# Order of work, tanh buffers, first loads and last block of a decoder block on eight cores

## The diff under test

The order strings of all five engines are new. Among the last nine conv gate units of TensorE ("Vpccpcccctcctcmmm" before) now stands the first merge unit ("Vpccccmcctcctcmmm", with the last "p" moved ahead of it). Four tanh buffers are added at the addresses of the four exponential buffers pT; a tanh that uses one waits for the last products with v. The weights of the first three merge units are loaded earlier in GpSimd's order. The bank of the last transposes and of several units is another. The first tile and its weights are loaded in five parts of 2, 2, 2, 1 and 1 chunks instead of four of 2. On VectorE the copy of v block 8 stands ahead of both items that wait for the small loads ("q2v8v6u", before "2q6v8vu"); the copy of block 10 still stands behind item "8". The last output block is computed in two halves of 512 columns, each with its own residual sum and square sum, and on VectorE its variance items stand ahead of its centring passes instead of behind them.

```diff
 FB = 3
+
+PARTS = ((0, 2), (2, 4), (4, 6), (6, 7), (7, 8))
 NTH = 4
 NSGA = 4
 NSL = 6
...
 ORDER = {
     "pe": (
-        "iiiiiiiiiiiiiiiiiiiiivvvvqkgiiiiiiiiiiiiiiiiiiiiivvvvqkgbabaqkvvvvbaRqkvvvvbababababababababababababasCsspgssppqsspCpsspkpsspkpsspCpsspkpssp"
-        "spCpsspgsspppsspppssptspskpsspMpsspqpssppqsptspspsVpsspqpssppCsptsppsgsppsspqsspCpsspkpssptpspgssppsCpsskpsspkpsspCpspgpsspptspskpssMpsspqps"
-        "sppgpspsptspsVpsspqpsspqppssCpsstppgsspppqsspCsspkpsstppgssppsCpsskpsspkpsspCpspgpsspptspskpssMpsspqpssppgpspsptspsVpsspqpsspqppssCpsstppgsp"
-        "spcsspppssCpsscpsspstppsgpsspCsppcpsspcspsppCsspgpsspptspscpssppMspcspspgsspptspcVpccpcccctcctcmmmmmmmmmmoommoommmmmmoommoommmmmmmoommmoommm"
-        "mmoommmmmoo"),
+        "iiiiiiiiiiiiiiiiiiiiiiiiiiiivvvgvqkiiiiiiiiiiiiiiiviiviivviiqkgbabaqkvvvvbaRqvkvvvbbbaaaabbbabaababaabbababasCsspgssppqspsCsspppksspkpssCpss"
+        "pppskpspsCpssgsppsppsspsppspstpskpsspMsppqsspppsqsppstspsVspqsppppssCsppstspgpspsspqsspCpssppkssptpsgpspspspCsskpssppkpssCsppgsppstspskppssM"
+        "ppssqppspsgpssppptssVpssqpsppspqpssCsptspsgpppsqpsspCsspkssptppgssppspCspkpssskppssCspgpsppstppssksspMppsspspqspsgpsppptspsVssppsqpsqppssCps"
+        "tpsspgsspcppspspsCsspcpsspstppsgsspCpsppcsspcspspppCspsgssppptsscpspppsMspcpspsgspspptspcVpccccmcctcctcmmmmmmmmmoommoommmmmomommoommmmmmmoom"
+        "mmoommmmomommmmmohh"    ),
     "act": (
-        "vvkgvvkgbbkvvbklvvbbbbbbbbbbbbbeeeSgeeeeeeSkeekeeSeekeeeoooeeSgeeoooeeeeeekeeMeeeoooeeeeeeeLReoooeeeyeegeeyyeeySeeSkeeegeeeoooeeSkeekeoooeeS"
-        "geeeekeeMeeeoooegeeeeeeLoooeeReeyeeygeeyySeeeeSkeegeeeoooeeSkeekeoooeeSgeeeekeeMeeeoooegeeeeeeLoooeeReeyeegeyeyeceeeySSeeceeeegoooeeeScoooee"
-        "ceeeeSgeeeeceooMoeeceegeeeLRcyoooyccyccycccccGGGGGGGGGGGGGGGGGGGGQQNNGGGGQQNNGGGGGGGGGGGGQQNNGGGGQQNNGGGGGGGGGGGGGGQQNGGNGGGGQQNGGNGGGGGGGGQ"
-        "QNGGNGGGGGGGGQZQZ"),
+        "vvgkvvkgbbkvvbklvbbvbbbbbbbbbbbeeegeeeeSSeekeekeeSeeekeeoooeeSeogooeeeeeeekeeMeeeoooeeeeeeLeRoooeeeyeegeeeyeeySeeykeSeegeeeooSoeekeekoeooeeS"
+        "geeeekeeMeeoooeegeeeeLeeoooeeReeyeegyeeyeeyeeSkeSegeeeoooeSkeeekeoooeegSeeeekeMeeeeoooegeeeeeLeooeoeReeyeeyegeyeceeeySSeeceeeegoooeeeceoooec"
+        "eeSeSegeeeeceoooMeeceegeeeLRcoyoyocycccccycccGGGGGGGGGGGGGGGGGGGGQQNNGGGGQQNNGGGGGGGGGGGGQQNNGGGGQGQNGNGGGGGGGGGGGGQGQNGGGGGNQGQGNGNGGGGGGGQ"
+        "QNGGGNGGGGGGGQPZPZ"    ),
     "dve": (
-        "01vvqgvvqguu2q6v8vu34q7vvu5uuuuuuuuuuuuygqyyyrlodgsmrlofFdTsmfFMCCCqCqrloTdVsmfqFyrloTdAUsmgfFqAUAyUAUTgyrlodsmfyFrlodgTsmfFMCCCqCrlogdTsVmf"
-        "FqrloqdysTAUmfgFAUAqUAUyTgyrlodsmfyFrlodgTsmfFMCCCqCrlogdTsVmfFqrloqdyTAUsmgfAUAUFcyAUcTgrloydsmcfFrlocdysmfgFTcMrloCCcdCCgsTmfFVcAUrloAccdU"
-        "AcTsmcUfFcTAUccccwWwWwWwWwWwWwWwWwWwWRijRhijhGDwWGDwWRijRhijhGDwWGDwWwWwWwWwWRijRhijhGDwWGDwWRijRhijhGDwWGDwWwWwWwWwWwWRijRhijhwWwWwWRijRhij"
-        "hwWwWwWwWwWRijRhijhHwWwWHwWwWwWRnzzijRnzijzEE"),
+        "01vvqgvvqguuq2v8v6u34q7vvuuuuu5uuuuuuuuygqyyyrlodgsmrlofFdTsmfCFqMCCqrloTdVsCqmfFyrloTdAsmgUqfFyAAUUATUgyrlodsmyrfFlogdTsmfqCMFrClogdTsVmfFq"
+        "CCrloqdyATUsmgfFAqAUyAUUTgyrlodsmfyFrlogdTsmfCFMCqCCrlogdTsmVqfFqrlodyATUsmgfAAFcyUUAcTUgrloydsmcrofclFdysmgfTFcrCClocMCdgCsTmVfcFArUAlcAodc"
+        "cUTcsmUcfcFcTAccUwwWwWWWwWwwwWwWwWWwRiWRjhijGhwDGWWwDRijRihjhGwWGDwWDWwWwwWwRiWjRhijGhDWwGDwRWijRhijGhDwWwGDwWwWwWwWWwRiWRjhijhwwWwWWRRijijh"
+        "hwWWwwWwWWRwijRihjhHWwHwwWWwWwWRnizjezenijzzEE"    ),
     "pool": (
-        "xxxxxxxxxxxxxxxxxxxx1xxxxYYYYoxQpoQpoQpSSSoYSQpYYoQpYoQpxoQpoSQSSYpSYYoQpYoQpoQpoSSSQSYpcYcoYQpcocQxYxpcocQpSSScoxcQcSpcccxxxxxxxxxxxmxxxxcc"
-        "mccmmmmmmmmrrmmrrmmmmmmrrmmrrmmmmmmmrrGmDmmGDrrGmDmmGmDmrrmDmDmmmrZrZ"),
+        "xxxxxxxxxxxxxxxxxxxxxxxx1xxxYYYoQxpoYQpoQpSSYoQpSSYYoQpYoQpoxQpoSSQSpYSYYoQpYoQpoQpoSQSYpSSYccoQYpcocQYxpcxocQpxxxSScSSocQcpcccxxxxxxmxxxxxm"
+        "xmcmxmmcmccmmmrrrrmmmmmmmmrrmrrmmmmmmmmrrGmDmmGDrrGmmDmGDmrmrmDmmmmDrZrZ"    ),
     "sp": (
-        "12uuuuuuuuuuuuuuuunxxxxxssxxssxxssxxssxxssxxssxssssss"),
+        "12uuuuuuuuuuuuuuuuxnxxsxxsssxxsxxxxsssxxsssxxxsssssss"    ),
 }
 
-UNIT_BANKS = "45674567456745674567456745674567456745674567333333333333333333333333333333333333333333334536734567"
-TH_SLOTS = "0123012301230123012300123123010231230012132301230123130231023120"
-GATE_SLOTS = "0123203120312031"
+UNIT_BANKS = "47653467456745676567456745674547454645675347333333333333333333333333333333333333333333334567644766"
+TR_BANKS = "3333333333333554"
+TH_SLOTS = "3330101211213021301013121123001021301312010121010254026147204531"
+GATE_SLOTS = "1023132021301032"
...
-    pe = {"i": [("init", t, k, bank) for t in range(2) for k in range(3) for bank in (4, 5, 6, 7, 1, 2, 3)],
+    pe = {"i": [("init", t, k, bank) for t in range(2) for k in range(4 - t) for bank in (4, 5, 6, 7, 1, 2, 3)],
           "q": unit("q", q), "k": unit("k", k), "g": unit("ga", ga), "v": unit("v", range(NTB)), "b": unit("b", mt), "a": unit("a", mt),
           "c": unit("gc", gates["pe"]), "C": each("conv", tc), "M": each("mean", range(4)), "V": each("var", range(4)), "R": [("rows",)],
           "s": each("scores", range(len(STEPS))), "p": each("pv", range(len(STEPS))), "t": each("tr", TILES), "m": each("mg", merge_units()),
-          "o": each("out", range(NTB))}
+          "o": each("out", range(NTB - 1)), "h": [("outh", b, 0), ("outh", b, 1)]}
...
-    loads = [x for k in range(4) for x in (("x0", k), ("wv", k), ("wh0", k))] + [("x1", k) for k in range(4)]
+    loads = [x for k in range(len(PARTS)) for x in (("x0", k), ("wv", k), ("wh0", k))] + [("x1", k) for k in range(4)]
...
+            elif kind == "tr":
+                banks = [int(next(given_tr))]
+            elif kind in ("conv", "mean", "var"):
...
+    pt_off = A.p
     pT = [A.alloc("pT", [128, 2, 512], BF16) for _ in range(4)]
+
+    th += [A.alloc_at("th", [128, 512], F32, pt_off + 2048 * i) for i in range(4)]
...
-            q.wait_ge("wv%d" % k if b > 3 else "whp%d" % k, 16)
+            for i in (k,) if t == 0 else (3, 4) if k == 3 else (k,):
+                q.wait_ge("wv%d" % i if b > 3 else "whp%d" % i, 16)
             what = ("v", 4 * t + b - 4) if b > 3 else ({1: "q", 2: "k", 3: "ga"}[b], 0, t)
             left, right = unit_sides(*what)
-            for c in (2 * k, 2 * k + 1):
+            for c in range(*PARTS[k]) if t == 0 else (2 * k, 2 * k + 1):
...
+        def out_half(k, hf):
+            ti, r = k // 4, k % 4
+            bank = plan.bank["outh", k, hf]
+            wait_emptied(("outh", k, hf))
+            for c in range(KC):
+                q.wait_ge("mt", no["mt", ti, 256 * (r // 2), c])
+                q.wait_ge("wo%d" % c, 16)
+                ins = e.matmul(ps[bank][:, :], mergedT[ti % 2][:, c, r * 128:(r + 1) * 128], wout[:, c, hf * 512:(hf + 1) * 512],
+                               start=(c == 0), stop=(c == KC - 1))
+            ins.then_inc(signals["outh"], 1)
...
+            if plan.th[key] >= NTH:
+                q.wait_ge("pv", len(STEPS) - 3 + plan.th[key] - NTH)
             e.activation(out=th_of(*key), in_=bank, func=AF.Tanh, **more).then_inc(signals[kind], 1)
...
+            elif kind == "sqrh":
+                k, i = a
+                half = slice(512 * i, 512 * i + 512)
+                q.wait_ge("residh", i + 1)
+                q.wait_ge("sqr", no["sqr", k - 2])
+                e.activation(out=junk[k % 2][:, half], in_=hres[k % NSL][:, half], func=AF.Square, scale=D ** -0.5,
+                             accum_out=bst[k % NSL][:, 2 + i:3 + i]).then_inc(signals["sqrh"], 1)
...
+            elif kind == "residh":
+                k, i = a
+                sl = k % NSL
+                half = slice(512 * i, 512 * i + 512)
+                q.wait_ge("outh", i + 1)
+                q.wait_ge("xres%d" % (k % NXR), 16 * (k // NXR + 1))
+                q.wait_ge("y%d" % sl, 16 * (k // NSL))
+                e.scalar_tensor_tensor(out=hres[sl][:, half], in0=xres[k % NXR][:, half], scalar=ALPHA, in1=ps[plan.bank["outh", k, i]][:, :],
+                                       op0=ALU.mult, op1=ALU.add, accum_out=bst[sl][:, i:i + 1]).then_inc(signals["residh"], 1)
+            elif kind == "st1" and a[0] == NTB - 1:
+
+                k, = a
+                sl = k % NSL
+                q.wait_ge("neg", no["neg", k])
+                q.wait_ge("sqrh", 1)
+                e.scalar_tensor_tensor(out=bst[sl][:, 4:5], in0=nmr[sl][:, 1:2], scalar=nmr[sl][:, 1:2], in1=bst[sl][:, 2:3],
+                                       op0=ALU.mult, op1=ALU.subtract).then_inc(signals["st1"], 1)
+            elif kind == "st2" and a[0] == NTB - 1:
+                k, = a
+                sl = k % NSL
+                q.wait_ge("st1", no["st1", k])
+                q.wait_ge("sqrh", 2)
+                e.scalar_tensor_tensor(out=bst[sl][:, 5:6], in0=bst[sl][:, 3:4], scalar=LN_EPS, in1=bst[sl][:, 4:5],
+                                       op0=ALU.add, op1=ALU.subtract).then_inc(signals["st2"], 1)
             elif kind == "st1":
```

(58 more changed lines are left out.)

## The computation

```python
proj = h @ w_in[l]                                   # (S, 5632), S = 2048, D_MODEL = 1024
q, k, v, g_attn, glu, g_conv, gates = jnp.split(proj, SPLITS, axis=-1)
o = diff_attention(q, k, v, lam, rel_bias)           # 4 heads, causal, T5 bias, softmax1 - lam * softmax2
o = rms_norm(o, subln_w[l]) * (1.0 - lambda_init)
y_attn = (o.reshape(B, S, ATTN_WIDTH) * jax.nn.silu(g_attn)) @ w_attn_proj[l]
a, bgate = jnp.split(glu, 2, axis=-1)
u = causal_depthwise_conv(a * jax.nn.sigmoid(bgate), conv_w[l], conv_b[l])
u = layer_norm(u, conv_ln_g[l], conv_ln_b[l])
u = jax.nn.silu(u) * jax.nn.silu(g_conv)
y_conv = u @ w_conv_proj[l] + b_conv_proj[l]
gate_attn, gate_conv = jnp.split(gates, 2, axis=-1)
merged = jax.nn.sigmoid(gate_attn) * y_attn + jax.nn.sigmoid(gate_conv) * y_conv
h = layer_norm(DEEPNORM_ALPHA * h + merged @ w_out[l], post_ln_g[l], post_ln_b[l])
```

## Baseline

| what | value |
|---|---|
| time, median of 3 runs | 650.56 us (649.62 to 651.17) |
| the profiled execution's own time | 649.61 us |
| its span, slowest core (all cores 644.7 to 648.1) | 648.1 us |
| TensorE matmul busy | 593.0 us, 92% |
| VectorE / ScalarE / GpSimd busy | 298.9 / 305.3 / 214.7 us |
| moved by DMA | 48.27 MB, mean 74 GB/s |
| mean granted TensorE clock, by core | 0.981 to 0.990 |

### One profiled run, no edit

How to read it: one execution, slowest core, us unless ns; L and a number is a source line. 1 busy time by engine, 2 the same in 40 slices (tenths; PEclk the granted TensorE clock), 3 DMA queues, 4 the chain that set the end, 5 groups by cost and what they waited for, 6 DMA issues and landing times.

```text
span 648.1 us, 12391 instructions; the slowest of 8 cores (644.7 to 648.1 us)
## 1 busy us (share of the span) xinstructions
PE 593.0 (92%) x4223; PEld 310.2 (48%) x4282; DVE 298.9 (46%) x524; ACT 305.3 (47%) x462; POOL 214.7 (33%) x214
## 2 busy tenths in 40 slices
PE   3896999999999999899988986899999999999993
PEld 1342444454555555455544542344444444467771
DVE  1123321213666356635563676722266336634366
ACT  0221111367788778777886655322244233324442
POOL 8000000003162325222443437762222222227852
PEclk9998999999999999999999998899999999999997
DMA  8994272012301112121011434299123023112322
GB/s 110 169 154 73 62 135 36 12 51 53 77 16 40 49 37 55 43 52 43 1 40 31 73 61 97 43 165 212 36 97 131 32 66 122 74 29 82 145 90 83
DMA packets 28322, 48.27 MB, mean 74 GB/s; under 512 B 6079, under 2 KB 19812, under 8 KB 27876
## 3 DMA queue, kind: packets, MB, share of 16 engines
q0 software_dynamic: 9152, 19.93, 19.9%
q1 hardware_dynamic: 19108, 27.54, 13.8%
HBM read 50.13 MB, written 8.39 MB: 90 GB/s over the span
## 4 chain that ended last, share of the span: by engine, by line
PE 70%; DMA 8%; DVE 6%; issue 5%; POOL 4%; ACT 3%; SPq 2%; DVEq 0%; ACTq 0%; POOLq 0%
PE pd L509 43%; PE pd L673 8%; PE pd L622 8%; PE pd L564 5%; PE pd L602 5%; DMA xT<-xt 4%; DMA bcp<-b_conv_proj 2%; PE pd L592 2%; SPq L1233 1%; DMA wg<-w_gate 1%; DMA u<-upad 1%; POOL xT L1089 1%; DVE od L988 1%; ACT pT L742 1%; DVE th L825 1%
## 5 line engine op out<-in xcount | busy, mean ns | idle before, releaser
L742 ACT ACTIVATE pT<-pd 128x1024 bf16<-128x1024 f32 (+3 forms) x160 | 138.0, 901 | 37.7 <-PE pd L602 33.5
L509 PE MATMUL pd<-xT,wg 128*128 128x512 bf16 (+1 forms) x629 | 116.6, 336 | 1.5 <-DMA wg<-w_gate 0.9
L622 PE MATMUL pd<-vaug,pT 128*128 128x130 bf16 x1088 | 85.6, 221 | 2.6 <-ACT osb L751 1.7
L509 PEld LDWEIGHTS pd<-xT,wg 128*128 128x128 bf16 x640 | 62.5, 98 | 50.2 <-issue 1.4
L622 PEld LDWEIGHTS pd<-vaug,pT 128*128 128x128 bf16 x1088 | 65.2, 98 | 40.8 <-issue 31.3
L509 PE MATMUL pd<-xT,wh 128*128 128x512 bf16 x311 | 73.9, 379 | 8.3 <-DVE sga L825 3.2
L791 ACT ACTIVATE sg<-pd 128x512 f32<-128x512 f32 (+1 forms) x80 | 39.0, 508 | 87.2 <-PE pd L509 76.5
L1181 POOL TENSOR_TENSOR mergedT<-sg,sg 128x512 bf16<-128x512 f32 (+1 forms) x40 | 45.8, 1148 | 87.1 <-DVE sg L1013 87.1
L715 ACT ACTIVATE th<-pd 128x512 f32<-128x512 f32 x48 | 28.4, 599 | 75.9 <-PE pd L509 56.0
L509 PE MATMUL pd<-xT,wab 128*128 128x512 bf16 x251 | 58.1, 392 | 5.1 <-DVE vaug L891 4.7
L673 PE MATMUL pd<-wout,mergedT 128*128 128x512 bf16 x249 | 55.7, 379 | 0.5 <-POOL mergedT L1181 0.2
(11 more groups left out here) (121 smaller groups left out, 739.0 us busy)
## 6 DMA issues: line engine op xcount, KB each, us to landing
xres<-x SPq DMA_DIRECT2D x16, 512.0 KB, 3.5
y<-hres SPq DMA_DIRECT2D x14, 512.0 KB, 2.6
u<-upad SPq DMA_DIRECT2D x192, 33.8 KB, 1.9
wg<-w_gate POOLq DMA_DIRECT2D x8, 512.0 KB, 14.3
wh<-w_head POOLq DMA_DIRECT2D x3, 768.0 KB, 9.0
u<-upad SPq DMA_DIRECT2D x64, 33.7 KB, 1.9
xT<-xt POOLq DMA_DIRECT2D x8, 256.0 KB, 16.1
wab<-w_ab POOLq DMA_DIRECT2D x4, 512.0 KB, 16.7
```

The lines of the kernel that those rows point to most:

```text
L509: ins = e.matmul(out, left(c), right(c), start=(c == 0), stop=(c == n - 1))
L622: ins = e.matmul(ps[own][:, col:col + 130], pT[i % 4][:, c, (rr - r) * 128:(rr - r + 1) * 128], vaug[:, j, h, :], start=(j == 0 and first) ...
L742: e.activation(out=pT[i % 4][:, :, 0:ncol], in_=src[:, :, 0:ncol], func=AF.Exp, scale=SCALE).then_inc(signals["exp"], 1)
```

## On the chip

Run time stayed within half a per cent, up by 0.43%.

The changed kernel takes 653.59 us (652.27 to 654.23) against 650.41 us before: the ratio is 1.0043, interval 1.003 to 1.0056. It is slower by 3 us, where 641.5 us was forecast. One of the five executions of the changed kernel, 695.44 us with the cores of one die at a lower clock, is left out of the range and of the ratio.

A forecast was written before the change was run, and what follows sets the result against it. TensorE was taken to bound the kernel, with 593.0 of 648.1 us in matmuls. Gains of 7 (gate units), 0.5 (start) and 1.6 (end), with attention 0, summed to 9.1 us, so 641.5 us; range 634.5 to 647.

The forecast's parts named there:

- 0 plus or minus 2 us: Attention stage: the reordered attention was counted as no gain or loss, give or take 2 us.
- slower case: Whole kernel: gate stalls kept, start's stall moved and lengthened, some 3 us of small attention waits; 652.5 us, chance 0.04.
- gate stalls: Last conv gate units: TensorE waited twice 3.5 us for VectorE's gate item; reused banks might keep these waits.
- start's stall: Start: TensorE waited 4.68 us because VectorE's copy of v block 8 stood behind the small loads; might move and lengthen.
- 7 us: Last conv gate units: gain counted, of at most 11 us, as VectorE still works its backlog in order.
- holes: Last conv gate units: TensorE's waits, most of which a merge unit of some 5.2 us was to fill.
- 0.5 us: Start: next q unit 3 us earlier, at 64.9 instead of 67.96 us, but half clock costs 3; 0.5 counted.
- five-part load: Start: would shorten some first waits, 12.6 us in all, but run into the same later wait; counted 0.
- nothing instead of 1.6 us: End: last residual sum halved and power overlapping the centring would bring the final pass about 1.6 us earlier.

## Looking back

### Why the prediction was wrong

**The main cause is the reshuffled order of the attention stage, which the forecast counted as 0 plus or minus 2 us.** It costs 6.0 us: the stretch from the first score to the last norm's variance matmul took 263.3 us before and 269.3 after. Put back alone, on all engines, it made the changed kernel take 647.5 us, 0.9957 of the kernel before; changed alone in the kernel before, it gave 656.6 us, 1.009. The forecast looked for a win in TensorE's idle time and at its half clock alone, since TensorE is 92% busy, and gave no working for the 0. Its slower case had some 3 us of small waits there. That was the step that failed: the order cost 6 us, and the waits hardly changed; what came were stretches at half clock and more changes between kinds of matmul. With the attention order put back, the rest of the change gains 3 us, well short of the 9 us forecast; that is the second step that failed, mainly in the gate units. The slower case, 652.5 us, came near the measured 653.6, in part by luck: the gate stalls were indeed kept, but the start's stall got shorter and the attention stage lost twice its 3 us, not in waits.

**What the 6 us are made of.** The gaps between matmul starts give three parts. This is accounting; no run took one part away alone.

- Some 3.2 us, an estimate of 1.6 us for each, are two stretches of 3.4 us at a granted clock of 0.50, which is 1.2 GHz, near 160 and 330 us. Before there were none in attention on any core, and none with the old order put back. In the changed kernel the two cores that lacked the second stretch took 1.6 us less for attention than the others, and so did four such cores in the run with one placing near 158 us undone. Ahead of the first, TensorE had waited 2.25 us for an exponential; but breaking that wait into pieces of 0.48, 0.53 and 0.66 us left the clock falling all the same, and the first quarter of attention at 59.2 us. Before, with waits of 0.48, 0.52, 0.20 and 0.75 us at that place, the clock had stayed. What tips it is open.
- 2.0 us are more changes between kinds of matmul, 246 instead of 224, at about 0.1 us each. TensorE goes over to scores 116 times instead of 101. Each time costs about 0.1 us on the way in (152 ns from start to start where products with v follow each other at 57) and 0.1 on the way out (318 ns instead of 216). Scores use 64 rows of the array, the others 128. The Trainium skill, page TensorEngine Tiling (Array Packing), section Key Properties, says that changing the tiling mode drains TensorE; this trace agrees, as a gap of 0.1 us on either side.
- About 0.8 us is left for the rest. The waits outside the half-clock stretches add up to nearly the same, 19.6 before and 19.1 to 19.8 after. They only have other names: exponentials and the convolution's bank instead of the attention gate.

**Which engine's order is to blame can't be said, because it is none alone.** With the attention order of TensorE alone put back, the changes of kind fell to 23.2 us as before, but the waits rose to 25.2 and the kernel took 657.3 us. With TensorE's alone changed in the kernel before, the kernel took 660.2 us. The orders of the engines fit each other in both kernels; the new fit is 6 us worse. Which placing of which item makes it so is open. The one place that was tried, near 158 us, with a product with v and two exponentials back in their old positions, did not (652.7 us, not to be told from the changed kernel).

**Gate units: weight and clock came back in part, the waits were not filled.** 7 us were counted for the merge unit between the gate units, the eight tanh buffers and the early weights, most of it for holes that the merge unit would fill. From the fourth variance matmul to the third merge unit, the stage gained 2.4 us. The wait for the weight did vanish, 0.91 us on the slowest core and nothing on four of the eight. The loss at half clock there fell from some 3 us to 1.7, and on two cores to nothing. But TensorE's waits for VectorE only went from 7.0 to 6.6 us: the merge unit, 5.2 us of work, did not fill them. It was followed by new ones of 1.63, 1.61 and 1.66 us, since the gate units come later by its length, so VectorE's gate items come later, and with them the last tile's epilogue and transpose, which began 27.4 us after the variance matmul instead of 25.8. Moving that epilogue ahead on VectorE made it worse, 657.1 us and a stage of 45.3: its sum of squares then waited 2.46 us for GpSimd, and held up the gate items behind it. As far as these runs show, the stage goes at the pace of a chain over four engines, and work put on TensorE fills only as much as doesn't delay that chain.

**Start: the path was right.** The forecast said that the stall would move from v block 8 to v block 10 and the gain be 0.5 us. TensorE's next unit was forecast at 64.9 us and began at 65.70, after a wait of 3.51 us and mostly at half clock; 0.69 us of the difference is VectorE's copy of block 10 itself, which the forecast left out. The first score came 0.2 us later than before in the median, with a spread of 4 us over the cores. The five-part load was said to give nothing, and no gain shows, but no run tried it alone.

**End: nothing instead of 1.6 us.** From the last matmul's end to the final pass it took 5.3 us before (637.64 to 642.91) and 5.2 after (640.10 to 645.27). The halving worked as such: the second residual took 0.68 us instead of 1.22, and the power ran beside the centring. Two things took it back. One half of the centring of the block before stood on VectorE between the two residuals, so the second began 0.9 us after its matmuls ended. And the one-column variance item took 1.24 us instead of 0.15, since it fell on GpSimd's addition, 642.15 to 643.42, and ended with it. It did so on all eight cores, 1.24 to 1.25 us beside an addition of 1.26 to 1.27. The Trainium skill, page SBUF — State Buffer, section Who interferes with whom, has a VectorE instruction with two SBUF inputs contend with a GpSimd instruction that reads SBUF, the later one blocked until the first ends. The trace agrees with it. Without that, some 0.8 of the 1.1 us could be saved, an estimate: the next variance item also needs ScalarE's second square, which ended at 642.62 us.

**The sum.** Forecast: -7 - 0.5 - 1.6 + 0 = -9.1 us. By the stage medians it was -2.4 + 0.2 + 0 + 6.0, with -0.3 in the merge units, or +3.5 us; the times say +3.2.

### What to carry to other kernels

When a change reorders a stage that already runs well, that stage is a term of the sum with its own risk, not a zero: the same work on all engines cost 6 us more in another order, and mixing the two orders made it 7 to 9 us longer than the better one. Price a reordering by counting what it changes, such as how often TensorE goes between kinds of matmul, and measure it even so: that count gave 2 of the 6 us here. Filling a wait with independent work gains only if the filled-in work doesn't delay the items that the wait's releaser depends on.

### What the runs showed of the hardware

A pair of score matmuls on 64 rows between other matmuls costs 0.1 us to enter and 0.1 to leave, and so does a group of convolution matmuls; 22 more such changes made 2 us. A 3.4 us stretch at 1.2 GHz cost 1.6 us in attention. It came on some cores of a kernel and not on others at the same instruction, so a kernel's cores can differ by that with no difference in their waits. A VectorE operation on one column took as long as the GpSimd addition that it met, 1.24 us instead of 0.15.
